# Single-bank PSUM rings, scaled attention outputs and split transposed copies in a two-layer hybrid attention kernel

**Profile.** One profiled execution on the slowest core, in us unless ns is written; L12 is line 12 of the kernel. 1 busy time (PEld: TensorE's weight loads), 2 busy tenths in 40 slices (PEclk: granted clock), 3 DMA queues, 4 the chain that ended last, 5 costly groups with the idle time before them and its releaser, 6 DMA issues.

```text
span 1404.2 us, 18323 instructions
## 1 busy us (share of the span) xinstructions
PE 1298.5 (92%) x6530; PEld 1061.5 (76%) x6530; DVE 736.5 (52%) x1394; ACT 646.3 (46%) x1150; POOL 65.8 (5%) x153
## 2 busy tenths in 40 slices
PE   5999768899999999999999977789999999999995
PEld 5996455578888888888889854556888888888884
DVE  6436457825555555633363565675355555564333
ACT  4336456824554544423252564576345444453232
POOL 1003001001000000000000400100000000000000
PEclk9999879999999999999999998899999999999998
DMA  6330100123233333332133110001233333323211
GB/s 206 107 92 1 61 0 1 46 83 92 87 95 90 90 106 103 105 97 98 51 101 99 50 60 1 1 16 60 61 105 90 90 106 104 90 90 120 94 56 60
DMA packets 121479, 107.55 MB, mean 77 GB/s; under 512 B 3874, under 2 KB 110980, under 8 KB 121424
## 3 DMA queue, kind: packets, MB, share of 16 engines
q1 hardware_dynamic: 119200, 102.71, 23.9%
q0 software_dynamic: 1360, 3.45, 0.9%
q10 hardware_dynamic: 864, 0.66, 0.2%
HBM read 104.71 MB, written 2.10 MB: 76 GB/s over the span
## 4 chain that ended last, share of the span: by engine, by line
PE 80%; DVE 10%; ACT 5%; issue 3%; DMA 1%; POOL 0%; SPq 0%; ACTq 0%; POOLq 0%; DVEq 0%
PE ps L1284 23%; PE ps L1285 23%; PE ps L1286 23%; PE ps L1447 3%; DVE probs L1080 3%; PE ps L1430 2%; ACT probs L785 2%; PE ps L1482 1%; DMA raw<-in_w_in_dram 1%; DVE probs L960 1%; ACT probs_t L795 1%; DVE x L980 1%; DVE probs L1098 1%; PE ps L1436 1%; PE ps L1435 1%
## 5 line engine op out<-in xcount | busy, mean ns | idle before, releaser
L1284 PE MATMUL ps<-ht_hi,w_hi 128*128 128x512 f32 (+2 forms) x776 | 298.6, 385 | 2.5 <-DVE w_lo L531 2.5
L1285 PE MATMUL ps<-ht_lo,w_hi 128*128 128x512 f32 (+2 forms) x776 | 297.3, 383 | 0.0
L1286 PE MATMUL ps<-ht_hi,w_lo 128*128 128x512 f32 (+2 forms) x776 | 297.1, 383 | 0.0
L531 DVE TENSOR_TENSOR w_lo<-raw,w_hi 128x1024 fp32r<-128x1024 f32 (+4 forms) x196 | 218.8, 1140 | 105.7 <-ACT w_hi L524 96.2
L524 ACT ACTIVATE w_hi<-raw 128x1024 fp32r<-128x1024 f32 (+4 forms) x196 | 187.1, 982 | 104.0 <-PE ps L1286 100.5
L1229 DVE SCALAR_TENSOR_TENSOR conv<-ps,cols,conv 128x510 f32<-128x510 f32 (+1 forms) x176 | 127.7, 746 | 182.9 <-ACT conv L885 175.6
L1284 PEld LDWEIGHTS ps<-ht_hi,w_hi 128*128 128x128 f32 x776 | 146.8, 189 | 30.8 <-DVE w_lo L531 2.9
L1285 PEld LDWEIGHTS ps<-ht_lo,w_hi 128*128 128x128 f32 x776 | 146.9, 189 | 28.3 <-issue 0.5
L1286 PEld LDWEIGHTS ps<-ht_hi,w_lo 128*128 128x128 f32 x776 | 147.0, 189 | 27.8
L1284 PE MATMUL ps<-w_hi,ht_hi 128*128 128x430 f32 (+1 forms) x392 | 148.6, 379 | 4.7 <-DVE ht_lo L967 4.0
L1285 PE MATMUL ps<-w_lo,ht_hi 128*128 128x430 f32 (+1 forms) x392 | 145.5, 371 | 0.0
(11 more groups left out here) (170 smaller groups left out, 1585.0 us busy)
## 6 DMA issues: line engine op xcount, KB each, us to landing
raw<-in_ffn_w_up_dram SPq DMA_DIRECT2D x88, 512.0 KB, 4.4
raw<-in_ffn_w_down_dram SPq DMA_DIRECT2D x44, 512.0 KB, 3.7
raw<-in_w_in_dram SPq DMA_DIRECT2D x32, 430.0 KB, 3.4
raw<-in_w_out_dram SPq DMA_DIRECT2D x16, 512.0 KB, 3.8
raw<-in_nsa_cmp_w_dram SPq DMA_DIRECT2D x8, 512.0 KB, 3.8
x<-in_x_dram SPq DMA_DIRECT2D x4, 512.0 KB, 6.4
out_dram<-probs SPq DMA_DIRECT2D x4, 512.0 KB, 2.6
raw<-in_mla_w_uq_dram SPq DMA_DIRECT2D x4, 384.0 KB, 3.0
```

The source lines that it names most:

```text
L531: last = nc.vector.tensor_tensor(d(w_lo)[:, :, d0:d1], r(raw)[:, :, r0:r1], d(w_hi)[:, :, d0:d1].bitcast(F32), ALU.subtract)
L1284: mm(o, lhs[0], rhs[0], start=start, stop=False)
L1285: mm(o, lhs[0], rhs[1], start=False, stop=False)
L1286: return mm(o, lhs[1], rhs[0], start=False, stop=stop)
```

**Starting point.**

| what | value |
|---|---|
| median of three runs | 1405.76 us (1397.05 to 1406.35) |
| profiled execution | 1406.01 us, its span 1404.2 us |
| mean granted clock of TensorE | 0.969 |
| TensorE matmul busy | 1298.5 us (92%) |
| VectorE busy | 736.5 us (52%) |
| ScalarE busy | 646.3 us (46%) |
| chain that ended last | TensorE 80%, VectorE 10%, ScalarE 5%, issue 3% |

**Reference program.**

```python
# 8 MLA heads: one causal softmax each
logits = einsum('bqhd,bkhd->bhqk', qi, k) * scale
p = masked_softmax(logits, kpos <= qpos)
o_mla = einsum('bhqk,bkhd->bqhd', p, v)
# 8 NSA heads: three branches, each with its gate
pc = masked_softmax(lc, cmp_end <= qpos)
o_cmp = einsum('bghqc,bcgd->bqghd', pc, v_cmp)
# o_slc: selected keys (here all causal keys), o_win: a window of 512
o = gi[..., 0:1] * o_cmp + gi[..., 1:2] * o_slc + gi[..., 2:3] * o_win
x = x + concatenate([o_mla, o_nsa]) @ w_out[l]
x = x + conv_ffn(rms_norm(x, ffn_norm[l]), ...)
```

**Modification.** The scores of a large unit (query blocks 2 and 3) use one bank for each head from a ring of three (0 to 2), those of a small unit one bank for both heads; the transposes do the same in banks 3 and 4, later also 5. Before, scores had two pairs of banks and transposes one pair. Semaphores count heads instead of units. The side work's items alternate between banks 5 and 7.

Probabilities are no longer scaled. Once in a group, VectorE writes reciprocal row sums (times the gate) into a tile, TensorE transposes it, ScalarE copies it back, and VectorE multiplies the group's output by it. The NSA branches, then, aren't summed in PSUM but by VectorE. Of a large unit's transposes ScalarE copies the first head and VectorE the second. The output projection begins a fourth weight slot before the last group's outputs are needed.

```diff
+def turn_uses(u):
+    return [(u, 0), (u, 1)] if ORDER[u % T] >= 2 else [(u, 0)]
+def ring(uses, banks):
+    table, last = {}, {}
+    for use, allowed in uses:
+        bank = min((b for b in allowed), key=lambda b: (last[b][0] if b in last else -1, b))
+        table[use] = bank, (last[bank][1] if bank in last else None)
+        last[bank] = len(table), use
+    return table
-ITEM_STEP = [3, 5, 10, 12, 14, 16, 17, 23]
+ITEM_STEP = [3, 5, 9, 10, 12, 13, 15, 22]
+ITEM_BANK = [5, 7, 5, 7, 7, 5, 5, 5]
...
+                def evac_turn(u):
+                    blocks, q = unit(u)[0] + 1, unit(u)[0] % 2 * P
+                    act.wait_ge(t_done, at(t_done, l, turns(u, 0)))
+                    if u >= T:
+                        act.wait_ge(pv_done, at(pv_done, l, u // 2 - 1))
+                    bank = TURN_BANK[u, 0][0]
+                    if big(u):
+                        activate(pt_half(u)[:, 0, 0:blocks, q:q + P],
+                                 ps[:, bank, 0:blocks * P].rearrange("p (b q) -> p b q", q=P), ACT.Copy).then_inc(pt_act, 1)
+                    else:
+                        activate(pt_half(u)[:, :, 0:blocks, q:q + P],
+                                 ps[:, bank, 0:2 * blocks * P].rearrange("p (a b q) -> p a b q", a=2, q=P), ACT.Copy)\
+                            .then_inc(pt_act, 1)
+                def evac_factors(g):
+                    act.wait_ge(fac_done, at(fac_done, l, g + 1))
+                    activate(onorm[:, g % 2, :], ps[:, FAC_BANK[g][0], :], ACT.Copy).then_inc(fac_out, 1)
...
-                def scale_probs(u):
-                    n = (unit(u)[0] + 1) * P
-                    dve.wait_ge(exp_done, at(exp_done, l, u + 1))
-                    v.reciprocal(rinv[:, u % 4, :], rsum[:, u % 4, :]).then_inc(dve_chain, 1)
...
-                            last = v.tensor_scalar(row, row, r[:, s:s + 1], gates[:, i, c:c + 1], ALU.mult, ALU.mult)
-                    last.then_inc(p_done, 1)
+                def evac_turn(u):
+                    blocks, q = unit(u)[0] + 1, unit(u)[0] % 2 * P
+                    dve.wait_ge(t_done, at(t_done, l, turns(u, 1)))
...
+                    v.tensor_copy(pt_half(u)[:, 1, 0:blocks, q:q + P],
+                                  ps[:, TURN_BANK[u, 1][0], 0:blocks * P].rearrange("p (b q) -> p b q", q=P))\
+                        .then_inc(pt_dve, 1)
+                def factors(g):
+                    dve.wait_ge(exp_done, at(exp_done, l, 2 * T * (g + 1)))
+                    v.reciprocal(fac[:, :, :], rsum[:, g % 2, :, :]).then_inc(dve_chain, 1)
...
+                        tt(place, wide_fac, gates[:, :, c:c + BR + 1:BR].unsqueeze(3).broadcast_to([P, T, 2, VD]), ALU.mult)\
+                            .then_inc(fac_ready, 1)
+                def normalize(g):
+                    f = onorm[:, g % 2, :]
+                    if g >= H // 2 and g % 2 == 1:
+                        dve.wait_ge(cmp_done, at(cmp_done, l, (g - H // 2) // 2 + 1))
+                        f0 = onorm[:, 0, :]
+                        tt(f0, ps[:, 6, :], f0, ALU.add).then_inc(dve_chain, 1)
+                    dve.wait_ge(pv_done, at(pv_done, l, 2 * g + 2))
+                    dve.wait_ge(fac_out, at(fac_out, l, g + 1))
+                    tt(f, ps[:, out_bank(g), :], f, ALU.mult).then_inc(on_done, 1)
+                    if g >= H // 2 and g % 2 == 1:
+                        dve.wait_ge(dve_chain, ch.next())
+                        dve.wait_ge(on_done, at(on_done, l, g + 1))
+                        tt(f, f, f0, ALU.add).then_inc(sum_done, 1)
...
                 def turn(u):
-                    pe.wait_ge(p_done, at(p_done, l, u + 1))
-                    if u >= 1:
-                        pe.wait_ge(pt_done, at(pt_done, l, u))
+                    for h in range(2):
+                        pe.wait_ge(exp_done, at(exp_done, l, 2 * u + h + 1))
+                        if h == 0 or big(u):
+                            turn_read(TURN_BANK[u, h][1])
...
+                def spread(g):
+                    pe.wait_ge(fac_ready, at(fac_ready, l, g + 1))
...
+                    for i in range(T):
+                        last = nc.tensor.transpose(ps[:, bank, i * P:(i + 1) * P], onorm[:, g % 2, i * P:(i + 1) * P],
+                                                   ident[:, :])
+                    last.then_inc(fac_done, 1)
...
+                    if T_LAG <= s < U + T_LAG and (s - T_LAG) % T == T - 1:
+                        spread((s - T_LAG) // T)
...
+                for t in range(2):
+                    project_out(t, FILL, [ht_hi[:, FILL, :], ht_lo[:, FILL, :]], False, False)
+                pe.wait_ge(on_done, at(on_done, l, NG))
```

More of the change, by code:

```diff
@@ L554, in half_blocks, with turns, big, pt_dve_count @@
             return max(unit(u)[0], unit(u - 1)[0]) + 1
[L556 to L561, removed]
-            n = (unit(u)[0] + 1) * P
-            if u >= U_MLA and 2 * n <= S:
-                return ps[:, 2 * (u % 2), 0:2 * n].rearrange("p (a n) -> p a n", a=2)
-            return ps[:, 2 * (u % 2):2 * (u % 2) + 2, 0:n]
+        def turns(u, h):
+            return 6 * (u // T) + [0, 2, 4, 5][u % T] + h + 1
+        def big(u):
+            return unit(u)[0] >= 2
+        def pt_dve_count(u):
+            return 2 * (u // T) + u % T + 1
+        def score_place(u, h):
+            n = (unit(u)[0] + 1) * P
+            return ps[:, SCORE_BANK[u, h][0], 0:n] if big(u) else ps[:, SCORE_BANK[u, 0][0], h * n:(h + 1) * n]
+        def out_place(pair):
+            return pair % 2 if pair < H // 2 else 1
+        def out_bank(g):
+            return 6 if g < H // 2 else 6 + g % 2
         @block.gpsimd
@@ L798, in evac_out @@
-                def evac_out(pair, bank):
-                    act.wait_ge(pv_done, at(pv_done, l, pair_done(pair)))
-                    activate(ht_hi[:, pair, :], ps[:, bank, :], ACT.Copy).then_inc(oh_done, 1)
+                    for h in range(2):
+                        row = probs[:, u % 3, h, 0:n]
+                        act.wait_ge(max_done, at(max_done, l, 2 * u + h + 1))
+                        activate(row, row, ACT.Exp, scale=-1.0, bias=nmax[:, u % 4, h:h + 1],
+                                 accum_out=rsum[:, u // T % 2, unit(u)[0], h:h + 1]).then_inc(exp_done, 1)
@@ L802, in item_hi @@
                 def item_hi(n):
-                    kind, i = ITEMS[n]
+                    (kind, i), bank = ITEMS[n], ITEM_BANK[n]
                     act.wait_ge(it_tp, at(it_tp, l, n + 1))
@@ L808, in item_hi @@
                         if kind == "k":
-                            ins = activate(ks[own, 2 * (2 * i + e), :], ps[own, 7, :], ACT.Copy)
+                            ins = activate(ks[own, 2 * (2 * i + e), :], ps[own, bank, :], ACT.Copy)
                         elif kind == "q":
-                            ins = activate(qs[own, 2 * i + e, :], ps[own, 7, :], ACT.Copy, scale=HD ** -0.5)
+                            ins = activate(qs[own, 2 * i + e, :], ps[own, bank, :], ACT.Copy, scale=HD ** -0.5)
                         else:
-                            tok = ps[own, 7, :].rearrange("p (c m two) -> p two m c", two=2, m=MT // 2)
+                            tok = ps[own, bank, :].rearrange("p (c m two) -> p two m c", two=2, m=MT // 2)
                             for part in range(2):
@@ L818, in item_hi @@
                     ins.then_inc(it_act, 1)
-                for s in range(U + LAG):
+                for s in range(U + LAG + 2):
                     if s < len(STEP_PROJ):
@@ L825, in _ @@
                     if 0 <= s - T_LAG < U:
-                        evac_pt(s - T_LAG)
+                        evac_turn(s - T_LAG)
+                    if LAG <= s < U + LAG and (s - LAG) % T == T - 1:
+                        evac_factors((s - LAG) // T)
                     if s < U:
@@ L831, in _ @@
                         activate(gates[:, :, :], gate_e[:, :, :], ACT.Exp, scale=-1.0).then_inc(gate_exp, 1)
[L832 to L836, removed]
+                    g = (s - LAG - 1) // T
+                    if s > LAG and (s - LAG - 1) % T == T - 1:
+                        if g < H // 2:
+                            evac_out(g)
+                        elif g % 2 == 1:
+                            evac_out(H // 2 + (g - H // 2) // 2)
                     if s in ITEM_STEP:
@@ L1101, in out_lo @@
-                def out_lo(pair, bank):
+                        dve.wait_ge(t_done, at(t_done, l, turns(u - 3, 1 if big(u - 3) else 0)))
+                    for h in range(2):
+                        dve.wait_ge(sc_done, at(sc_done, l, 2 * u + (h + 1 if big(u) else 2)))
+                        v.tensor_tensor_reduce(probs[:, u % 3, h, 0:n], score_place(u, h), causal[:, S - n:S], -1.0, -NEG,
+                                               ALU.add, ALU.min, nmax[:, u % 4, h:h + 1]).then_inc(max_done, 1)
@@ L1102, in out_lo @@
+                def out_lo(pair):
                     dve.wait_ge(oh_done, at(oh_done, l, pair + 1))
```

(100 more changed lines are left out.)

221 lines of the change are left out of this document (105 added, 116 removed).

**Predicted.** No attention engine was taken as full; the round from scores to next scores and shared banks set the pace. Steady groups 7 us, earlier groups 8, less 1 at the end: 14 us a layer, 28 in all; 1378 us, between 1350 and 1402.

**Effect.** The kernel now needs 3.7% less time.

The changed kernel takes 1350.05 us (median of four runs, 1347.68 to 1350.76), the kernel before 1401.64 us beside it (1397.05 to 1406.35). The ratio is 0.963, 95% interval 0.958 to 0.967: 51.6 us less by the medians, 56.0 us by the spans of the two profiled executions.

A forecast was written before the change was run, and what follows sets the result against it.

The forecast's parts named there:

- the sum: Attention of each layer: steady groups 7 us and earlier groups 8 us gained, longer end 1 us given back, so 14 us.
- the second term: Six steady groups a layer: without scaling in each unit's round, 10.0 to about 8.8 us a group, 7 us gained.
- The direction and the place of the bound: Attention of both layers: no engine full, the units' round and shared banks set the pace; faster by over 1%, chance 0.70.
- The early groups, 8 us a layer: Groups before the steady part, with side work now alternating between two banks: lose 8 us more a layer, part of it clock.
- How the scaling hurt: VectorE scaling between exponent and transpose: about 1.2 us of latency for a large unit, and as much busy time, removed.
- The clock: Early groups beside side work: TensorE's granted clock lowered, 0.76 and 0.89; its recovery counted as part of the 8 us.
- The steady part, 7 us a layer: Six steady groups: 10.0 to about 8.8 us each, TensorE's 8.35 us and the new transposes becoming the bound.
- The split copy of the transposes: Copy of a large unit's transposes: one of 1.02 us becomes two of about half, on two engines.
- The added transposes, 6 to 15 us of TensorE a layer: Four for each of 12 groups a layer, 0.31 or nearer 0.13 us each; off the unit's own round.
- The rival: If TensorE already sets the pace, 96 new transposes add 30 us: 1425 us; slower by over 1% had chance 0.11.
- The longer end, 1 us: End of each layer's attention: normalize, add, copy, subtract take longer and give back 1 us.

**Why the prediction was right in its direction and wrong in its size.**

The main cause of the measured 51.6 us (1401.64 to 1350.05 us): in the part of each attention where side work (turning queries and keys, the compressed branch) runs beside the units, TensorE waits far less, above all for VectorE (13.1 us of waits before, 3.6 us after), and so its clock no longer falls. That part, called the side stretch here, covers the first seven of the twelve groups; it went from 124.3 to 94.2 us in each layer, twice 30.1 us, which is more than the whole gain. The other five groups are called the steady part.

The step that failed is the sum's split of the gain: 8 us a layer in the early groups as a side effect, and 7 us in six steady groups because the scaling leaves each unit's own round. Measured were 30.1 us in the side stretch and, in the steady part, a gain of 1.1 us in one layer and a loss of 0.7 us in the other. Cut after the sixth group, as the forecast cut it, the gains are 26.9 and 27.0 us for the early groups and 4.2 and 2.4 us for the steady ones. The latency on which the second term rests cost nothing measurable: with the transposes no longer waiting for the scaling, the old kernel took 1404.8 us, against 1403.2 us with the wait.

- **The direction and the place of the bound.** Forecast: no engine is full in the attention, waits between them set the pace, so the time falls by more than 1%. That held for the side stretch, where TensorE stood idle for 26.0 of 124 us before and for 8.1 of 94 us after. The forecast of 1378 us was 28 us below the median it started from; the drop was nearly twice that.
- **The early groups, 8 us a layer.** The forecast had read 62 of 80 us busy and the granted clock of 0.76 and 0.89, and still priced them as a side effect. Two parts of the change each cut the waits there, the removal of the scaling and the side work's second bank. With the scaling alone taken out of the old kernel, and no division in its place, the stretch fell to 105.8 us (1365.5 us in all); with the change but the side work back on one bank, at its old steps, it was 109.7 us (1380.4 us), and with the change but the scaling put back 106.4 us (1386.7 us); with the whole change it is 94.2 us. The removal of the scaling alone brings 17 to 19 us of 30 and the rest of the change without it 18 us, so the gain can't be split between them by adding up. What the banks of scores and transposes bring alone was not tried.
- **How the scaling hurt.** Forecast: as 1.2 us of latency in the unit's own round from scores to transposes. Refuted: with the scaling still done by VectorE but the transposes not waiting for it, the old kernel took 1404.8 us, ratio 1.000 (0.998 to 1.003). With the scaling taken out of VectorE's work too it took 1365.5 us, so it hurt as work in VectorE's queue. Where it stood ahead of the read that frees the side bank this can be seen: in one such place TensorE's wait went from 3.23 to 2.12 us without scaling; in the changed kernel, where two banks let the side work start a step earlier, such products wait 0.7 us in all, 5.7 us before.
- **The clock.** Forecast: part of the 8 us. It was far more. No wait there is longer than 3.23 us, but before the change the clock is at its lower level, 1.2 instead of 2.4 GHz, for 34 us of the 124, and never in that stretch after it. With useless transposes put into the old kernel's waits and nothing taken away, the granted clock of that stretch in layer 1 rose from 0.86 to 1.00, the stretch was 12.3 us shorter (11.1 us in layer 2), and the kernel took 1378.5 us, 25 us less. The Trainium skill, "TensorE: Matmul & The Clock Gate", section "What's actually happening", says that the throttled state is the default and activity releases it; this run agrees, in that added activity alone took the clock from 0.86 to 1.00.
- **The steady part, 7 us a layer.** Forecast: 10.0 to 8.8 us a group. Measured: 10.0 to 9.5 us, and the part as a whole moved by 1.1 us down in layer 1 and 0.7 us up in layer 2, where the clock fell once. The scaling was free there (47.1 us in the old kernel with and without it), so its removal had nothing to give; and a new wait came in, 1.83 us in every second group, when TensorE's products wait until VectorE has multiplied and added the two branches' outputs.
- **The split copy of the transposes.** Forecast as a gain. It is a loss: with both heads copied by ScalarE the changed kernel takes 1341.4 us, 8.6 us less, though the two were run at different times.
- **The added transposes, 6 to 15 us of TensorE a layer.** 40 of them, overlapping at 279 ns each, kept TensorE busy for 6.3 us, so about 7.6 us for the 48 of a layer; TensorE's busy time in the side stretch fell by 12.1 us all the same. The rival, that they would bring the time to 1425 us, needed a TensorE that already set the pace; it was idle for 26 of 124 us.
- **The longer end, 1 us.** The last products with the values end 1.2 to 1.3 us later, counted from the last row maximum, but the last addition of the projected attention to x only 0.1 to 0.2 us later. Some 2 us a layer are lost behind that, which the sum doesn't hold: in the feed-forward part, whose code is the same, products of one kind take 396 instead of 391 ns. The cause stays open; with the change but the scaling put back they take 390 ns.

**What to carry to other kernels.**

Where one engine stands idle between waits, don't ask how busy the others are, but what stands in their queues ahead of the operation that it waits for; work that looks free by its share (VectorE 52% busy, its scaling hidden in the steady part) can cost 17 us in each attention where a shared bank makes someone wait behind it. Give dependent pieces of side work two banks in turn (here, with the earlier steps that this allows, 13 to 15 us of each attention) before trying anything finer. And when TensorE's granted clock falls in a stretch of short waits, price the stretch at full clock too: filling the waits with useless work is a cheap test of that, and here a gain of 1.8% in itself.

**What was unexpected of the hardware.**

- Waits of at most 3.23 us each in the side stretch of the kernel before, with TensorE busy in 98 of 124 us by the profile, were enough to bring its clock to the lower level for 34 us of that stretch. 132 more transposes of a unit matrix, put into the waits, kept it up for the whole of that stretch in layer 1.
- Two scalings of 512 elements on VectorE took 2.28 us, where another such pair took 1.00 us (at 195.10 us), while GpSimd subtracted one operand in SBUF from another. In the timeline of the kernel before the two stand together:

```profile
215.83 1.91 POOL L661 TENSOR_TENSOR vm<-vm,cstat 128x1024 f32<-128x1024 f32 x1 [38.02 <-DVE cstat L1136]
...
216.20 2.28 DVE L1098 TENSOR_SCALAR probs<-probs,rinv,gates 128x512 f32<-128x512 f32 x2
```

The Trainium skill, "SBUF — State Buffer", section "SBUF: two separate sides", says that VectorE in some of its modes and GpSimd share one pair of ports as an exclusive lock, the loser waiting for the whole instruction. The trace agrees as far as it goes: the first of the two scalings took 1.82 us and ended at 218.02 us, only after GpSimd's operation at 217.74 us. All ten scalings of this kernel that took over 0.8 us (0.83 to 1.82 us) overlap a GpSimd operation of 1.03 to 1.92 us and end 0.15 to 0.28 us after one ends; the other 182 took at most 0.55 us. The change takes the scalings out of VectorE's queue, but what that alone is worth was not measured.
